# Output product of seven of nine token tiles from seven products of block sums, its weights streamed from DRAM

## The edit

For tiles 1 to 7 the output product is split into 2 x 2 blocks: 128 tokens by 512 inner rows by 512 columns. Seven products (`piece`, P1 to P7, 12 matmuls of 512 columns each) take the place of eight. Their left sides are blocks of the tile's gated mix, or sums of them (S1 to S4: GpSimd forms them in float32, ScalarE and VectorE split them into halves in the place that the `c_q` columns of the input weights had). Their right sides are blocks of `w_out`, or sums of them (T1 to T4). The sums T are formed once, in the opening: `w_out` is loaded a second time, in four steps (kk), GpSimd subtracts, ScalarE and VectorE split, and DMAs write the result to a DRAM store. The plain blocks and the `c_q` columns are written there too. From tile 2 on each tile reads eight units of 1 MB from the store (the `c_q` columns and seven right sides), through a ring of two buffers where `wo_hi` was. `take` (ScalarE) copies the partial sums of the products out of PSUM and `add` (VectorE) adds the others to them, in the space of `wo_lo`; the norm and `y_out` then work there. Tile 8 keeps its product, after its weights are loaded again into the space of `w_hi` and `w_lo`. The products A and D of a tile are kept until the sums are formed. Some semaphores are merged, and the lists of all five engines are in a new order, in the opening too, where the steps of `block_terms`, `blocks_hi` and `blocks_lo` stand between the work of tiles 1 and 2 (steps 0 and 1 at the end of tile 1, steps 2 and 3 at the head of tile 2).

```diff
+UNITS = ("c_q", "P1", "P6", "P5", "P7", "P4", "P3", "P2")
+PIECES = dict(P1=("A11", "B11", 0), P6=("S2", "T2", 0), P5=("S1", "T1", 1), P7=("S3", "T3", 0), P4=("A22", "T4", 0),
+              P3=("S4", "B22", 1), P2=("A12", "B21", 1))
+STORED = ("B11", "B12", "B21", "B22", "T1", "T3", "T4", "T2", "c_q")
...
+        store = nc.dram_tensor("w_store", (len(STORED), 128, 8 * 512), F16, kind="Internal").ap()
...
+        ring = [wo_hi[:, 4 * n:4 * n + 4, :].rearrange("p k n -> p (k n)") for n in range(2)]
+        work = wo_lo[:, :, :].rearrange("p k n -> p (k n)").bitcast(F32)
+        Y = [work[:, 1024 * n:1024 * n + 1024] for n in range(2)]
+        KEEP_D, KEEP_A = [work[:, 2048 + 512 * n:2560 + 512 * n].rearrange("p (j t) -> p j t", j=2) for n in range(2)]
+        sums = work[:, 3072:4096]
+        x_halves = [sums[:, 512 * n:512 * n + 512].bitcast(F16) for n in range(2)]
+        y_junk = x_halves[1].bitcast(BF16)
...
+            def keep_w_out():
+
+                sp.wait_ge(once["wohi"], 2 * KD)
+                sp.wait_ge(once["wolo"], 2 * KD)
+                for n, t in ((1, wo_lo), (0, wo_hi)):
+                    for q, name in enumerate(("B11", "B12", "B21", "B22")):
+                        k, col = 4 * (q // 2), 512 * (q % 2)
+                        sp.dma_start(stored(name)[:, n], t[:, k:k + 4, col:col + 512]).then_inc(once["wst"], 16)
...
+            def load_blocks(kk):
+
+                if kk == 0:
+                    sp.wait_ge(once["wst"], 16 * 10)
+                    sp.wait_ge(once["ot"], 2)
+                for m in range(2):
+                    if kk:
+                        sp.wait_ge(once["blo"], 2 * kk - 1 + m)
+                    k = kk + 4 * m
+                    sp.dma_start(blocks_in[:, 1024 * m:1024 * m + 1024], a["w_out"][128 * k:128 * k + 128, :]
+                                 ).then_inc(once["wold%d" % m], 16)
...
+            def keep_blocks(kk):
+
+                for m in range(2):
+                    sp.wait_ge(once["blo"], 2 * kk + 1 + m)
+                    for q, name in enumerate((("T1", "T3"), ("T4", "T2"))[m]):
+                        sp.dma_start(stored(name)[:, :, kk], blocks_out(kk)[:, m, :, 512 * q:512 * q + 512]
+                                     ).then_inc(once["tst%d" % (kk % 2)], 16)
...
+            def load_unit(t, n):
+
+                if n >= 2:
+                    sp.wait_ge(*(filled(t, "c_q") if n == 2 else at("pp", t - 1, n - 2)))
+                elif t > 2:
+                    sp.wait_ge(*at("pp", t - 2, 6 + n))
+                else:
+                    sp.wait_ge(once["tst%d" % n], 16 * 8)
+                if t == 2 and n == 0:
+                    sp.wait_ge(once["wst"], 16 * 10)
+                name = PIECES[UNITS[n]][1] if n else "c_q"
+                sp.dma_start(ring[n % 2], store[STORED.index(name)]).then_inc(s["rg%d" % (n % 2)], 16)
...
+            keep_w_out()
+            load_blocks(0)
             store_y(0, 0)
             load_x(2, 1)
+            load_res(1, 1)
+            for kk in range(4):
+                keep_blocks(kk)
+                if kk < 3:
+                    load_blocks(kk + 1)
             for i in range(2, NT + 1):
-                load_res(i - 1, 0)
+                load_unit(i, 0)
+                load_unit(i, 1)
+                load_unit(i, 2)
+                load_unit(i, 3)
+                load_unit(i, 4)
                 if i < NT:
                     load_x(i + 1, 0)
-                store_y(i - 1, 0)
-                load_res(i - 1, 1)
-                store_y(i - 1, 1)
+                load_unit(i, 5)
...
+        def block_terms(kk):
+
+            b = [blocks_in[:, 512 * n:512 * n + 512] for n in range(4)]
+            for m in range(2):
+                pool.wait_ge(once["wold%d" % m], 16 * (kk + 5))
+            for out, x, y in ((0, 1, 0), (1, 3, 1), (3, 3, 0), (2, 2, 3)):
+                pool.wait_ge(*own(pool))
+                pool.tensor_tensor(b[out], b[x], b[y], ALU.subtract).then_inc(*give1(pool, "badd"))
...
+        def token_sums(i, p):
+
+            over, under = (product_of(i, "AB"[p]), product_of(i, "CD"[p]))
...
+            S_ = sums.rearrange("p (n j t) -> p n j t", n=4, j=2)
+            A1, A2_ = over[:, :, 0:CH], over[:, :, CH:TT]
+            B1, B2_ = under[:, :, 0:CH], under[:, :, CH:TT]
+            pool.wait_ge(*own(pool))
+            pool.tensor_tensor(S_[:, 0], A2_, B2_, ALU.add).then_inc(*give1(pool, "pool"))
+            pool.tensor_tensor(S_[:, 2], A1, A2_, ALU.subtract).then_inc(*give1(pool, "pool"))
+            pool.wait_ge(*own(pool))
+            pool.tensor_tensor(S_[:, 1], S_[:, 0], A1, ALU.subtract).then_inc(*give1(pool, "pool"))
+            pool.wait_ge(*own(pool))
+            pool.tensor_tensor(S_[:, 3], B1, S_[:, 1], ALU.subtract).then_inc(*give(pool, "sa", i, 2 - p))
...
+            whi, wlo = w_hi, w_lo
+            if name == "c_q" and i >= 2:
+                if 0 in js:
+                    pe.wait_ge(*unit_at(i, 0))
+                held = ring[0].rearrange("p (s k n) -> p s k n", s=2, k=KD)
+                whi, wlo, col = held[:, 0], held[:, 1], 0
             for j in js:
-                for n, (w, h) in enumerate(((w_hi, hi), (w_hi, lo), (w_lo, hi))):
+                for n, (w, h) in enumerate(((whi, hi), (whi, lo), (wlo, hi))):
...
+        def left_of(name, kk):
+
+            if name[0] == "S":
+                n, col = 2 * int(name[1]) - 2 + kk // 2, AT["c_q"] + 128 * (kk % 2)
+                return [t[:, n, col:col + 128] for t in (w_hi, w_lo)]
+            k, c = {"A11": (kk, 0), "A12": (4 + kk, 0), "A22": (4 + kk, 1)}[name]
+            return [t[:, k, c * CH:c * CH + CH] for t in m_of(1)]
+
...
+        def piece(i, name):
+
+            n = UNITS.index(name)
+            left, _, bank_n = PIECES[name]
+            pe.wait_ge(*unit_at(i + 1, n))
+            if name == "P1":
+                pe.wait_ge(*at("mlo", i, place(i, "B") + 1))
+                if i == 1:
+                    pe.wait_ge(*at("yo", 0, 1))
+                    pe.wait_ge(*at("hlo", 2, 4))
+                else:
+                    pe.wait_ge(*at("tc", i - 1, 4))
+            elif name == "P6":
+                pe.wait_ge(*at("slo", i, 2))
+                pe.wait_ge(*at("tc", i, 1))
+            elif name == "P5":
+                if i > 1:
+                    pe.wait_ge(*at("ca", i - 1, 3))
+                    pe.wait_ge(*at("nl", i, 2))
+            elif name == "P7":
+                pe.wait_ge(*at("tc", i, 2))
+            elif name == "P4":
+                pe.wait_ge(*at("tc", i, 3))
                 pe.wait_ge(*at("mlo", i, 4))
-                if c == 1:
-                    pe.wait_ge(*at("yo", i, 1))
-                elif i + 1 < TURNED:
-                    pe.wait_ge(*at("hlo", i + 1, 4))
-                else:
-                    pe.wait_ge(*at("yo", i - 1, 2))
-            for p, (x, w) in enumerate(((hi, wo_hi), (hi, wo_lo), (lo, wo_hi))):
-                for k in range(KD):
-                    m = pe.matmul(op[0:C, 512 * n:512 * n + 512], x[:, k, c * CH:c * CH + C],
-                                  w[:, k, 512 * n:512 * n + 512], start=(p == 0 and k == 0), stop=(p == 2 and k == KD - 1))
-            m.then_inc(sem("yp", i), 1)
...
                 proj(i, "c_f", (0,))
                 proj(i, "c_f", (1,))
                 proj(i, "a_q", (0,))
+                proj(i, "a_k", (0,))
                 proj(i, "a_q", (1,))
-                proj(i, "a_k", (0,))
                 proj(i, "a_k", (1,))
                 values_proj(i, 0, (0,))
                 values_proj(i, 0, (1,))
                 values_proj(i, 1, (0,))
                 values_proj(i, 1, (1,))
                 scores(i, 0, 1)
+                proj(i, "d_v", (0,))
                 proj(i, "c_q", (0,))
                 proj(i, "c_q", (1,))
-                out_product(i - 1, 0, 0)
                 scores(i, 0, 2)
-                out_product(i - 1, 0, 1)
+                piece(i - 1, "P1")
+                proj(i, "d_v", (1,))
+                piece(i - 1, "P6")
+                transpose_x(i + 1, 0)
                 scores(i, 0, LAST)
-                proj(i, "d_v", (0,))
-                proj(i, "d_v", (1,))
+                proj(i, "d_z", (0,))
+                if not (i < NT):
+                    out_section(0, 0)
+                piece(i - 1, "P5")
+                piece(i - 1, "P7")
                 transpose_keys(i, 0)
-                out_product(i - 1, 1, 0)
-                out_product(i - 1, 1, 1)
+                scores(i, 1, 1)
+                updates(i, 0)
+                if not (i < NT):
+                    out_section(0, 1)
+                    tails_out(i)
                 attend(i, 0)
-                updates(i, 0)
-                scores(i, 1, 1)
+                piece(i - 1, "P4")
+                proj(i, "d_z", (1,))
                 recall(i, 0)
+                piece(i - 1, "P3")
                 pool_product(i)
```

(166 more changed lines are left out.)

861 lines of the change are left out of this document (457 added, 404 removed).

## The computation

```python
h = _rmsnorm(x, norm_pre[l])
c = _split_cols(h @ w_in[l])            # 15 column groups, 14 of them 256 wide
...                                     # o_a, o_b, o_c, o_d: one output per branch, each times silu of its own gate
mix = jnp.concatenate([o_a, o_b, o_c, o_d], axis=-1)
x = x + _rmsnorm(mix @ w_out[l], norm_post[l])
```

## Where the time went without the edit

| | |
|---|---|
| time, median of 3 runs | 973.33 us (973.2 to 974.08) |
| span of the profiled execution | 971.9 us, 24291 instructions |
| PE (TensorE matmul) busy | 941.3 us (97%) |
| DVE (VectorE) busy | 609.0 us (63%) |
| ACT (ScalarE) busy | 430.6 us (44%) |
| POOL (GpSimd) busy | 366.4 us (38%) |
| DMA, whole span | 56.08 MB, mean 58 GB/s |
| shares of the chain that ended last | PE 69%, DVE 13%, ACT 8%, DMA 4%, issue 3%, POOL 2% |
| of which the output product of tiles 1 to 7 | 15% |

### Profiler output for the unedited kernel

The page is one execution under the profiler, slowest core; times in us unless marked ns, Lnnn a source line. Parts: engine busy times, 40 slices in busy tenths (PEclk is TensorE's granted clock), DMA queues, the critical chain, the costliest instruction groups (busy, mean ns, idle before and its releaser), DMA issues.

```text
span 971.9 us, 24291 instructions
## 1 busy us (share of the span) xinstructions
PE 941.3 (97%) x10428; PEld 708.6 (73%) x10428; DVE 609.0 (63%) x1051; ACT 430.6 (44%) x835; POOL 366.4 (38%) x456
## 2 busy tenths in 40 slices
PE   3999999999999999999999999999999999999997
PEld 3866888766886588766886588857886677857783
DVE  6988886358753774448753675537754576447654
ACT  7966465333552354432642343433643334414423
POOL 1464440376006630267005640268004650067200
PEclk9999999999999999999999999999999999999999
DMA  9900531001310113001310104001220104001101
GB/s 336 383 18 5 183 96 65 1 14 54 69 42 2 44 35 99 1 1 45 79 54 2 44 24 109 2 1 46 66 66 2 45 23 88 1 1 46 66 7 44
DMA packets 41548, 56.08 MB, mean 58 GB/s; under 512 B 27808, under 2 KB 28633, under 8 KB 41433
## 3 DMA queue, kind: packets, MB, share of 16 engines
q1 hardware_dynamic: 41441, 54.53, 18.2%
HBM read 38.46 MB, written 9.86 MB: 50 GB/s over the span
## 4 chain that ended last, share of the span: by engine, by line
PE 69%; DVE 13%; ACT 8%; DMA 4%; issue 3%; POOL 2%; SPq 1%; DVEq 0%; ACTq 0%; POOLq 0%
PE pj L874 33%; PE op L1161 15%; PE pj L893 8%; DVE A L2234 3%; PE sc L964 2%; DVE xres L2127 2%; DMA h<-xres 1%; ACT xres L1534 1%; PE sc L1205 1%; PE op L1205 1%; ACT w_hi L1505 1%; DMA wo_hi<-in_w_units 1%; PE m L1073 1%; DVE wo_lo L2111 1%; PE pj L926 1%
## 5 line engine op out<-in xcount | busy, mean ns | idle before, releaser
L874 PE MATMUL pj<-h,w_hi 128*128 128x256 f16 (+1 forms) x3456 | 382.3, 264 | 0.5 <-ACT VI L1627 0.3
L874 PEld LDWEIGHTS pj<-h,w_hi 128*128 128x128 f16 x3456 | 308.2, 98 | 50.1 <-issue 9.2
L874 PE MATMUL pj<-h,w_lo 128*128 128x256 f16 (+1 forms) x1728 | 208.1, 263 | 0.0
L874 PEld LDWEIGHTS pj<-h,w_lo 128*128 128x128 f16 x1728 | 157.3, 98 | 17.4
L2234 DVE COPY_PREDICATED A<-cu8w,sc 64x384 f32<-64x384 uint8 (+1 forms) x168 | 74.0, 441 | 34.6 <-PE sc L964 31.3
L715 POOL TENSOR_TENSOR G<-B 128x256 f32<-128x256 f32 x17 | 12.2, 720 | 169.5 <-DVE B L2160 159.0
L2224 DVE COPY A<-sc 64x256 f32<-64x256 f32 x28 | 11.8, 421 | 86.6 <-PE sc L964 86.4
L893 PE MATMUL pj<-w_hi,h 128*128 128x512 f16 (+1 forms) x272 | 63.3, 379 | 0.0
L731 POOL TENSOR_TENSOR G<-G,Q 128x256 f32<-128x256 f32 x17 | 14.1, 828 | 113.9 <-ACT K L1485 96.6
L1161 PE MATMUL op<-wo_hi,m_hi 128*128 128x512 f16 x224 | 53.0, 379 | 0.0
L2452 DVE SCALAR_TENSOR_TENSOR X<-X 128x512 f32<-128x512 f32 x32 | 22.1, 692 | 49.2 <-ACT X L1485 46.8
(11 more groups left out here) (358 smaller groups left out, 1656.3 us busy)
## 6 DMA issues: line engine op xcount, KB each, us to landing
xin<-in_x_prompt SPq DMA_DIRECT2D x16, 512.0 KB, 4.4
wo_hi<-in_w_units SPq DMA_DIRECT2D x16, 512.0 KB, 7.4
xres<-in_x_prompt SPq DMA_DIRECT2D x15, 512.0 KB, 3.6
out_y_prompt<-xres SPq DMA_DIRECT2D x14, 512.0 KB, 2.6
wo_lo<-in_w_units SPq DMA_DIRECT2D x12, 512.0 KB, 7.0
xres<-in_w_out SPq DMA_DIRECT2D x8, 256.0 KB, 3.2
gpost<-in_w_out SPq DMA_DIRECT2D x8, 256.0 KB, 3.0
m_hi<-in_x_prompt SPq DMA_DIRECT2D x1, 512.0 KB, 5.4
```

The lines of the kernel that those rows point to most:

```text
L874: m = pe.matmul(b[:, j * T:(j + 1) * T], w[:, k, col + 128 * j:col + 128 * j + 128], h[:, k, :], start=(n == 0 and k == 0), stop=(n == 2 a ...
```

## Measured

Run time went up by 5.3%.

The kernel became slower: 1025.63 us (1023.97 to 1026.75, 4 runs) against 973.28 us before, a ratio of 1.0531 (95% interval 1.0516 to 1.0547). The profiled execution has a span of 1022.2 us, against 971.9 us.

A forecast was written before the change was run, and what follows sets the result against it. TensorE was taken to bound the stages where the change acts (busy 105.78 of 106.00 us in a tile). The sum was 973.3 - 18.1 (saving) + 7 (opening) + 3 (streaming and PSUM copies) = 965 us, range 954 to 978 us.

The forecast's parts named there:

- The saving: Output product, tiles 1 to 7: 84 matmuls in place of 96, saving 2.6 us a tile, 18.1 us over seven tiles.
- The opening: Before the c_q unit: four block-sum steps of 11 to 12 us end near 200 us; unit near 205; 7 us lost.
- The extra work of the other engines, some 5 us each a tile, fits in their idle time: In each tile: some 5 us more on each other engine, said to fit in idle time, with no loss counted.
- The streaming: Every tile: 8 MB through two buffers, about 5 us per 1 MB; with PSUM copies 0.4 us a tile, 3 in all.
- units of 8 us: Streamed units taking 8 us, not 5: stalls of 5 us a tile, about 997 us; slower by over 0.2% had 0.15.

## Review

### Why the prediction was wrong

The forecast was 965 us, in a range of 954 to 978 us; the kernel took 1025.6 us, where the kernel before took 973.3. The main cause is the chain that forms the sums of the weights once, in the opening: with the order of the lists that goes with it, it costs 27.5 us up to the end of tile 2, where 7 us were put down for it. A place in the lists where TensorE overtakes GpSimd costs another 15.5 us in tiles 3 to 7, where nothing was put down.

- **The saving** was put at 2.6 us a tile, from 12 matmuls fewer at the rate of the old product, 18.1 us in all. That much came off the product: from start to start it took 21.0 us a tile before, and 18.4 us in the kernel without the chain, the new order and the token sums of branches A and C. What failed is that the saving would reach the end of the kernel: new waits took it all. Even in that kernel TensorE's busy time in a tile fell by 2.0 us only (110.42 to 108.44 us), and a tile took 111.2 us, where it took 111.0 before.
- **The opening** was the step that failed most. The prediction put one step of the chain at 11 to 12 us, saw the four end near 200 us and the first streamed unit (c_q) land near 205 us, and charged 7 us for it at one point, TensorE's first use of that unit. It took the rest of the opening as it was. The steps took 16 to 18 us each: after the first, SyncE issued the stores of its result from 168.2 us on, the reload behind them from 171.0 us on, and that landed at 178.0 us. The unit was issued at 221.8 us, but TensorE didn't wait for it: it had been held up elsewhere, and came to it at 232.5 us. For each step stands in the lists of GpSimd, ScalarE, VectorE and SyncE, and whatever stands behind it in these lists waits with it. The chain costs 10.7 us in tile 2: without it that tile takes 112.1 us and not 122.8. The order of the lists ahead of it costs more. Without the chain, going back to the old order brings 14.2 us of time. With the chain it doesn't: the whole change with the old order of the opening, steps 0 and 1 of the chain at its end, took 1038.0 us, as TensorE then waits 27.3 us in one piece in tile 2. So the price of the chain up to the end of tile 2 is 27.5 us in the new order, with what that order costs, and 38.5 us in the old one. Whether some third order is cheaper wasn't tried. A further 7.6 us up to that point are left with the chain out and the opening in its old order. Of these 3.2 go with the token sums of branches A and C. For the other 4.4 the trace of that kernel names the stores of the plain blocks: VectorE waits 4.1 us for the last of them, and the work behind it starts at 147.8 us, where it started at 144.4 before; no run without these stores was made.
- **"The extra work of the other engines, some 5 us each a tile, fits in their idle time"** stood there without a price, beside mean busy times (GpSimd busy for 43 of 106 us). In tiles 3 to 7 the busy time of a tile grew by 10.8 us on GpSimd, 9.1 us on VectorE and 3.3 us on ScalarE. And a mean share says nothing about a stretch of 30 us in which GpSimd works almost without a break. The change puts 3.2 us of token sums into just that stretch, and lets TensorE come to the first scores of branch 1 some 8 us earlier than before, measured from the first scores of branch 0 (ready after 28 us, where they came after 36). GpSimd has its last product for these scores done 31.3 us after the first scores of branch 0, and had it 30.7 us after them before: it is hardly later, TensorE is earlier. TensorE waited 3.6 us there in tile 5, and in the 10 us around it the granted clock was 0.83. With the token sums of two branches left out, a tile fell from 114.2 to 111.1 us. With these scores later on TensorE and VectorE's list moved along, it fell as far with all the work kept: 1007.7 us. So it is the place against GpSimd's list, and not the load alone, that costs 3.1 us of a tile.
- **The streaming** was put at 5 us for 1 MB and 0.4 us of waits a tile. The units took 4.9 us; TensorE's matmuls waited for none of them, and its weight loads once, 0.3 us. With the streaming kept and the token sums of two branches left out a tile took 111.1 us, as before the change (111.0). The strongest way to a slower time that was named, units of 8 us, didn't come; the time went to that side by another way.
- **What remains**: even with the chain, the new order and the token sums of two branches taken away the kernel took 976.9 us, slightly more than before. In a tile the saving is given back in waits of 0.7 to 1.6 us for GpSimd and VectorE, or, with the lists moved, of 0.8 to 1.0 us for ScalarE. Whether a better order of all lists would leave a gain wasn't tried.

The clock made the waits dearer. TensorE's busy time rose by 5.9 us (941.3 to 947.2 us) though the change has 84 matmuls of 512 columns fewer, and the mean granted clock fell from 0.996 to 0.974. Behind the wait of 5.7 us in tile 2, 16 matmuls of a projection took 3.60 us, where the same group takes 1.91 us elsewhere in the tile; from 226 to 232 us the granted clock was 0.50.

### What to carry to other kernels

When TensorE is busy for nearly the whole of a tile (105.8 of 106 us before the change), an eighth off one product's matmuls is worth only what the lists of the other engines let through: look for the longest run in which a helper engine works without a break, and ask how much earlier TensorE will come to its end, rather than at mean busy shares. Work that is done once, but in a serial chain over three engines and DMA round trips, is to be charged for everything that stands behind it in each in-order list. And when a matmul group is moved in one engine's list, the lists of the engines that feed and drain it have to be moved with it: here moving the first scores of branch 1 on TensorE alone cost 7 us, and moving VectorE's list along brought 18.

### What the runs showed of the hardware

GpSimd's operations were slow beside certain operations of VectorE. The same copy of 128 x 256 took 0.40 us before; here are GpSimd and VectorE in the kernel after, in tile 5 (start us, length us, operation):

```profile
582.39 1.44 POOL L808 COPY h<-Q 128x256 f32<-128x256 f32 x1
583.80 1.19 POOL L812 TENSOR_TENSOR h<-h,Q 128x256 f32<-128x256 f32 x1
584.95 1.72 POOL L815 TENSOR_TENSOR h<-h,K 128x512 f32<-128x512 f32 x1
```

```profile
582.33 1.23 DVE L2765 TENSOR_TENSOR w_lo<-wo_lo,w_hi 128x1024 f16<-128x1024 f32 x1
583.47 0.91 DVE L2749 TENSOR_TENSOR m_lo<-X,m_hi 128x512 f16<-128x512 f32 x1
584.31 1.22 DVE L2467 SCALAR_TENSOR_TENSOR X<-Q,X 128x512 f32<-128x512 f32 x1
```

The copy started together with the split of the token sums, whose two inputs lie in SBUF, and ended 0.27 us after it; the two operations behind it took 1.19 and 1.72 us, where they take 0.74 and 1.27 us before. The Trainium skill, page SBUF — State Buffer, section Who interferes with whom, says that a VectorE instruction with two SBUF inputs contends with a GpSimd instruction that reads SBUF; the trace agrees, with 1.44 us in place of 0.40. In each of tiles 3 to 7 this copy (into h) ran beside that split and took 1.42 to 1.46 us; in tiles 2 and 8 of the same kernel, where the split didn't run beside it, it took 0.41 us. About 1.9 us of GpSimd's 30 us run come from these three rows. Of VectorE's three the first is new with the change; the other two stand in the list before as well, at other places against GpSimd's work.

TensorE's clock follows its waits. With the old opening and the chain kept, TensorE had no matmul for 27.3 us, and in the last 20 of them (190 to 210 us) the granted clock is 0.50, the lower of its two levels (1.2 of 2.4 GHz); in the kernel after the stretch of 10 us with the 3.6 us wait of tile 5 has 0.83:

```profile
595.00:605.00 10.00, 6.41 (x92) 4.72 (x91) 9.59 (x12) 1.56 (x3) 9.72 (x10) 0.83 0.63 256
```
